# Gated linear attention: decay sums behind the third value tile, keys scaled beside the sixth and seventh

## The chip, the cores and the metric

The kernel runs on one core of one Trainium2 chip. The metric is the device time of one execution in microseconds; the median of several runs is compared.

## The reference

The whole computation is two blocks of a language model on 256 tokens of width 1024 (272 tokens in the second block, which has 16 more in front). All is float32. The change lies in the gated linear attention of the second block: four heads, keys and queries of 128, values of 256, chunks of 64 tokens. Cut to what matters:

```python
q, k, v, r, lr = split(hn @ w_in)             # 512, 512, 1024, 1024, 16 columns
gk = log_sigmoid(lr @ w_gate + b_gate) / 16
...
bcum = cumsum(chunks(gk))                      # decay sums, per chunk of 64 tokens
q_dec = qf * exp(bcum)
k_dec = kf * exp(-bcum)
att = where(causal, q_dec @ k_dec.T, 0)
o_intra = att @ vf
chunk_kv = (kf * exp(b_last - bcum)).T @ vf
decay = exp(b_last)
...                                            # states: S = decay * S + chunk_kv, chunk by chunk
o = o_intra + q_dec @ states
o = rmsnorm(o, g_head) * silu(r)
return o @ w_out
```

## The kernel before

**Weight stream.** All weight matrices are one stream of 514 pieces of 128x1024 float32 (512 KB). SyncE loads them in order into a ring of six slots, each when the piece six before it has been used (semaphore `used`). Each piece is split in two: ScalarE writes the high part (`wh`, L1763), VectorE the remainder (`wl`, L1889). Both engines are written as in-order programs, in which `ahead(b)` splits the piece `b + 5`. Activations are split likewise into `xh` and `xl`. A matrix tile of 128 output rows is 8 x 3 products of 128x128 by 128x272 (L1639: high by high, high by low, low by high), accumulated in one of four banks `acc` of PSUM taken in turn; a bank is free once VectorE has emptied the tile that held it (`acc_used`).

**Order of the stage.** `gla_pe` first opens the low-rank tile (`gla_lr`) and three key tiles together, then computes the gate's arguments (L1020) into `mix[0..2]`, then the fourth key tile and the first three query tiles. Then it waits for `g_ls`, the gate rows, and makes the decay sums: 12 float32 products with a triangle of ones (L1028, 24 products in the trace), four heads into `mix[0..2]` and `stat`. The fourth query tile and the eight value tiles follow. Then come six groups of transposes of the values (L1040; those of the first half need value tiles 1 to 4, those of the second half tiles 5 to 8), three groups of transposes of the scaled keys (L1046, after all twelve multiplies, `g_eq`), and then the chunks: attention products (L1057), state products (L1067), outputs (L1089, L1092), with the eight gate tiles `gla_r` between them.

**ScalarE** (`gla_act`) takes absolute value, exponential and logarithm of the gate's arguments (L1118 to L1125), splits weights ahead, and then, head by head as the decay sums arrive, copies them (L1133) and takes the exponentials of both signs (L1134, L1135). After VectorE's differences it takes the exponential for the state keys (L1140) and the chunk decays (L1141), splits eight weight pieces, and copies the transposes out (L1148, L1152).

**VectorE** (`gla_dve`) empties each tile with `evac` (L1178, L1180), which also marks the bank free and then splits the weight piece five further on. The gate rows `gls` (L1196) stand behind the emptying of the second query tile. After the fourth query tile it waits for the copies of the decay sums and forms differences (L1202 to L1208). The query and key multiplies (L1214 to L1216), three to a head, stand behind the emptying of value tiles 1 to 4.

The order of work is written out by hand on each engine; no planner moves it.

Of the kernel before, what the change touches and what calls it, by code (L numbers as in the profile page):

```python
# [25 lines left out]
ALU = mybir.AluOpType  # L26
# [8 lines left out]
KD = D // P  # L35
# [29 lines left out]
BASE, TILE, SIZE = {}, {}, {}  # L65
# [73 lines left out]
def build(nc, a, out, upto):  # L139

    with ExitStack() as ctx:
        def sb(name, shape, dt=F32):
            return ctx.enter_context(nc.sbuf_tensor(name, shape, dt))

        def sem(name):
            return ctx.enter_context(nc.semaphore(name))
# [3 lines left out]
        xh, xl = sb("xh", [P, KD, L], F32R), sb("xl", [P, KD, L], F32R)  # L150
        sq = sb("sq", [P, KD, L])
        y = sb("y", [P, KD, L])
# [50 lines left out]
        def norm_of(u, post=False):  # L203
            return u if u < 5 else 5 + 2 * (u - 5) + (not post)

        def bank(name, t):
            if name.startswith("ffn") and name.endswith("_a"):
                return (mix + acc)[t % 7]
            if name == "gla_r":
                return mix[t % 2]  # L210
            return mix[2] if name == "swa_q" and t >= 3 else acc[(TILE[name] + t) % 4]
# [228 lines left out]
        def area(n):  # L440
            at["o"] += n
            assert at["o"] <= SCRATCH, at["o"]
            return scr[:, at["o"] - n:at["o"]]
# [372 lines left out]
        def nsa_dve(dve, step, ahead, tail):  # L816
# [153 lines left out]
        gkk = area(1088).rearrange("p (h t) -> p h t", h=4)  # L970
        gq = area(1088).rearrange("p (h t) -> p h t", h=4)
        gk = area(1088).rearrange("p (h t) -> p h t", h=4)
# [11 lines left out]
        gkr, gqr = (tg, ts), (tu, th)  # L984
        g_w, g_tri, g_lr, g_z, g_e, g_ln, g_ls, g_kr, g_b, g_bc, g_qr, g_dif, g_eq = (
            sem("g_" + s) for s in ("w", "tri", "lr", "z", "e", "ln", "ls", "kr", "b", "bc", "qr", "dif", "eq"))
        g_dec, g_v, g_vt, g_vc, g_kt, g_kc, g_r, g_rs, g_att, g_attc, g_kv, g_S, g_o, g_oc = (
            sem("g_" + s) for s in ("dec", "v", "vt", "vc", "kt", "kc", "r", "rs", "att", "attc", "kv", "S", "o", "oc"))
# [26 lines left out]
        def gla_pe(pe, gemm, begin, opening):  # L1015
# [4 lines left out]
                ins = nc.tensor.matmul(mix[n][0:w, :], ry[0:33, s:s + w], gwg[0:33, :], start=True, stop=True)  # L1020
            ins.then_inc(g_z, 1)
            gemm("gla_k", xh, xl, 0, None, first=3)
            gemm("gla_q", xh, xl, 0, None, last=3)
            pe.wait_ge(g_ls, 3)
            pe.wait_ge(g_tri, 2)
            for h in range(4):
                for n, (s, w) in enumerate(TOK):
                    ins = nc.tensor.matmul((mix + [stat])[h][:, s:s + w], gls[0:w, n, P * h:P * h + P], gtri[0:w, 0:w], start=True, stop=True)  # L1028
                ins.then_inc(g_b, 1)
            gemm("gla_q", xh, xl, 0, None, first=3)  # L1030
            gemm("gla_v", xh, xl, 0, None)
            pe.wait_ge(g_bc, 4)
            for n, (s, w) in enumerate(TOK):
                for e in range(2):
# [78 lines left out]
        def gla_act(act, step, ahead, residual):  # L1113
            ahead(BASE["gla_lr"])
            ahead(BASE["gla_k"])
            act.wait_ge(g_z, 1)
            for n, (s, w) in enumerate(TOK):
                nc.scalar.activation(ge[0:w, n, :], mix[n][0:w, :], ACT.Abs).then_inc(g_e, 1)  # L1118
            ahead(BASE["gla_k"] + 1)
            for n, (s, w) in enumerate(TOK):  # L1120
                act.wait_ge(g_e, n + 1)
                nc.scalar.activation(ge[0:w, n, :], ge[0:w, n, :], ACT.Exp, scale=-1.0).then_inc(g_e, 1)
            act.wait_ge(g_e, 6)
            for n, (s, w) in enumerate(TOK):
                nc.scalar.activation(ge[0:w, n, :], ge[0:w, n, :], ACT.Ln, bias=1.0).then_inc(g_ln, 1)  # L1125
            for m in range(2, 4):
                ahead(BASE["gla_k"] + m)
            for m in range(3):
                ahead(BASE["gla_q"] + m)
            for h in range(4):  # L1130
                act.wait_ge(g_b, h + 1)
                src = (mix + [stat])[h][:, 0:L]
                nc.scalar.activation(gb[:, h, :], src, ACT.Copy).then_inc(g_bc, 1)  # L1133
                nc.scalar.activation(gq[:, h, :], src, ACT.Exp, scale=1.0 / 16).then_inc(g_e, 1)  # L1134
                nc.scalar.activation(gk[:, h, :], src, ACT.Exp, scale=-1.0 / 16).then_inc(g_e, 1)  # L1135
                if h == 0:
                    ahead(BASE["gla_q"] + 3)
            act.wait_ge(g_bc, 4)
            act.wait_ge(g_dif, 3)
            nc.scalar.activation(gkk.rearrange("p h t -> p (h t)"), gkk.rearrange("p h t -> p (h t)"), ACT.Exp, scale=1.0 / 16).then_inc(g_e, 1)  # L1140
            nc.scalar.activation(gdec.rearrange("p h t -> p (h t)"), gdec.rearrange("p h t -> p (h t)"), ACT.Exp, scale=1.0 / 16).then_inc(g_dec, 1)  # L1141
            for m in range(KD):
                ahead(BASE["gla_v"] + m)
            for i in range(6):
                n, e = divmod(i, 2)
                act.wait_ge(g_vt, i + 1)
                w = TOK[n][1]
                nc.scalar.activation(gv[0:w, n, 512 * e:512 * e + 512], mix[i % 3][0:w, :], ACT.Copy).then_inc(g_vc, 1)  # L1148
            for n in range(3):
                act.wait_ge(g_kt, n + 1)  # L1150
                w = TOK[n][1]
                nc.scalar.activation(gkt[0:w, n, :], mix[n][0:w, :], ACT.Copy).then_inc(g_kc, 1)  # L1152
            for c, (s, w, n, base) in enumerate(CHUNKS):
                for m in range(2 * c, min(2 * c + 2, KD)):
                    ahead(BASE["gla_r"] + m)
                    act.wait_ge(g_r, m + 1)
                    nc.scalar.activation(sq[:, m, :], sq[:, m, :], ACT.Silu).then_inc(g_rs, 1)
                act.wait_ge(g_o, c + 1)
                nc.scalar.activation(y[:, :, s:s + w], acc[2 + c % 2][:, :].rearrange("p (m t) -> p m t", m=8)[:, :, 0:w], ACT.Copy).then_inc(g_oc, 1)
            act.wait_ge(g_oc, 5)  # L1160
            for m in range(KD):
                nc.scalar.activation(gsq[:, m, :], y[:, m, :], ACT.Square).then_inc(g_sq, 1)
            act.wait_ge(g_mean, 1)
            nc.scalar.activation(groot, mix[0][0:4, 0:L], ACT.Sqrt, scale=4.0, bias=eps[0:4, 0:1]).then_inc(g_root, 1)
            for m in range(KD):
                act.wait_ge(g_f, m + 1)
                nc.scalar.activation(hh[:, m, :], y[:, m, :], ACT.Copy).then_inc(m_hi, 1)
            for m in range(KD):
                residual(6, m, "gla_out")

        def gla_dve(dve, step, ahead, tail):
            def evac(name, m, out_, signal, count, scale=None):

                b = BASE[name] + m
                dve.wait_ge(used, b + 1)
                src = bank(name, m)[:, 0:L]
                if scale is None:
                    ins = nc.vector.tensor_tensor(out_, src, rx[:], ALU.mult)  # L1178
                else:
                    ins = nc.vector.scalar_tensor_tensor(out_, src, scale, rx[:], ALU.mult, ALU.mult)  # L1180
                ins.then_inc(signal, 1)
                dve.wait_ge(signal, count)
                dve.sem_inc(acc_used, 1)
                ahead(b)
# [11 lines left out]
                    nc.vector.scalar_tensor_tensor(gls[0:w, n, :], mix[n][0:w, :], 0.0, ge[0:w, n, :], ALU.min, ALU.subtract).then_inc(g_ls, 1)  # L1196
            for m in range(2, 4):
                evac("gla_q", m, gqr[m // 2][:, m % 2, :], g_qr, m + 1, float(P) ** -0.5)
            dve.wait_ge(g_bc, 4)
            for h in range(4):  # L1200
                v = gb[:, h, META:].rearrange("p (c t) -> p c t", c=4)
# [4 lines left out]
            nc.vector.tensor_tensor(gkk[:, :, 0:META], gb[:, :, META - 1:META].to_broadcast([P, 4, META]), gb[:, :, 0:META],  # L1206
                                    ALU.subtract).then_inc(g_dif, 1)
            nc.vector.tensor_copy(gdec, gb[:, :, META - 1:L:64]).then_inc(g_dif, 1)  # L1208
            for m in range(KD):
                evac("gla_v", m, y[:, m, :], g_v, m + 1)  # L1210
                if m < 4:
                    r, q = gkr[m // 2][:, m % 2, :], gqr[m // 2][:, m % 2, :]
                    dve.wait_ge(g_e, 15)
                    nc.vector.tensor_tensor(gq[:, m, :], gq[:, m, :], q, ALU.mult).then_inc(g_eq, 1)  # L1214
                    nc.vector.tensor_tensor(gk[:, m, :], gk[:, m, :], r, ALU.mult).then_inc(g_eq, 1)
                    nc.vector.tensor_tensor(gkk[:, m, :], gkk[:, m, :], r, ALU.mult).then_inc(g_eq, 1)  # L1216
            dve.wait_ge(mean_ok, norm_of(5) + 1)
            dve.wait_ge(g_dec, 1)

# [47 lines left out]

        mixers["pool_late"][5] = gla_pool_late
        mixers["pool"][5], mixers["pe"][5], mixers["act"][5], mixers["dve"][5] = gla_pool, gla_pe, gla_act, gla_dve

        at["o"] = 0
# [854 lines left out]
```

## Time and profile before

| | |
|---|---|
| median of 3 runs | 1884.06 us |
| lowest, highest | 1879.57, 1891.64 us |
| profiled execution, its own time | 1888.31 us |
| its span in the profile | 1886.1 us |
| TensorE products, busy | 1803.1 us (96%) |
| VectorE, busy | 1240.5 us (66%) |
| ScalarE, busy | 915.4 us (49%) |
| mean granted clock of TensorE | 0.967 |

Times in the profile count from the start of the span, of one execution. The gated linear attention lies between about 965 and 1140 us. A line such as L1639 is that of a helper which all matrix tiles use; tiles are told apart by order and time. TensorE's products are pipelined: each lasts about 0.29 us in the trace, while in a full tile one starts every 0.125 us. A float32 product is two products in the trace.

### The profile page before, as it was taken

To read this page: it belongs to the slowest core of one execution; us is meant where nothing else is said; L and a number is where in the kernel's file an instruction comes from. 1 tells how busy PE (TensorE), PEld (TensorE's weight loads), DVE (VectorE), ACT (ScalarE), POOL (GpSimd) and SP (SyncE) were. 2 spreads that over 40 slices of the span, in tenths; PEclk is the share of its full clock that TensorE was granted. 3 is DMA by queue.
4 is the path that set the end of the run, shared out by engine and by line. 5 is a ranking of instruction groups with operands and counts; after the bars stand their busy time and mean duration, and the time that the engine had idled before them with its cause. 6 is when DMAs were issued, how large, how long until landed. Compare 5 with 4: busy or idle time off the path is not lost.

```text
span 1886.1 us, 32992 instructions
## 1 busy us (share of the span) xinstructions
PE 1803.1 (96%) x13512; PEld 1692.3 (90%) x13512; DVE 1240.5 (66%) x2080; ACT 915.4 (49%) x1587; POOL 114.3 (6%) x150
## 2 busy tenths in 40 slices
PE   6989998999889999999998999999999999899997
PEld 6979996887569998999998869999999998699997
DVE  6867667775777766766556326765577756867664
ACT  7556443542665454444454224544364444645442
POOL 1001004400010001000000011000100000000000
PEclk9999999997899999999998869999999999999999
DMA  4214555541025556555533103555545554126553
GB/s 155 79 45 168 189 183 202 190 143 56 1 69 185 183 190 204 177 174 173 192 133 123 64 26 130 182 171 181 187 146 179 185 199 143 46 95 208 188 192 123
DMA packets 76037, 276.34 MB, mean 147 GB/s; under 512 B 8496, under 2 KB 9520, under 8 KB 75760
## 3 DMA queue, kind: packets, MB, share of 16 engines
q1 hardware_dynamic: 75168, 270.57, 43.1%
q8 instruction: 107, 1.75, 0.4%
q0 software_dynamic: 288, 2.30, 0.3%
q10 hardware_dynamic: 432, 1.38, 0.2%
q14 instruction: 42, 0.34, 0.1%
HBM read 273.16 MB, written 1.05 MB: 145 GB/s over the span
## 4 chain that ended last, share of the span: by engine, by line
PE 87%; DVE 7%; ACT 3%; DMA 2%; issue 1%; ACTq 0%; DVEq 0%
PE acc L1639 43%; PE mix L1639 19%; PE acc L1635 5%; PE mix L265 3%; PE acc L1636 2%; PE acc L1659 2%; DVE wl L1889 2%; DMA arrived<-in_w 1%; PE acc L1089 1%; PE mix L1659 1%; PE stat L1690 1%; PE acc L1092 1%; PE acc L1713 1%; PE mix L1713 1%; DVE xl L1901 1%
## 5 line engine op out<-in xcount | busy, mean ns | idle before, releaser
L1889 DVE TENSOR_TENSOR wl<-arrived,wh 128x1024 fp32r<-128x1024 f32 x514 | 641.3, 1249 | 400.9 <-ACT wh L1763 388.7
L1763 ACT ACTIVATE wh<-arrived 128x1024 fp32r<-128x1024 f32 x514 | 541.9, 1058 | 588.5 <-DMA arrived<-in_w 588.0
L1639 PE MATMUL acc<-xh,wh 128*128 128x256 f32 (+1 forms) x1504 | 429.8, 286 | 0.0
L1639 PE MATMUL acc<-xh,wl 128*128 128x256 f32 (+1 forms) x1504 | 427.4, 284 | 0.0
L1639 PE MATMUL acc<-xl,wh 128*128 128x256 f32 (+1 forms) x1504 | 427.1, 284 | 0.0
L1639 PE MATMUL acc<-hx,wh 128*128 128x256 f32 (+1 forms) x1664 | 302.9, 283 | 0.0
L1639 PEld LDWEIGHTS acc<-xh,wh 128*128 128x128 f32 x1504 | 284.8, 189 | 5.3 <-issue 4.7
L1639 PEld LDWEIGHTS acc<-xh,wl 128*128 128x128 f32 x1504 | 284.9, 189 | 0.0
L1639 PEld LDWEIGHTS acc<-xl,wh 128*128 128x128 f32 x1504 | 283.7, 189 | 0.2
L1639 PE MATMUL mix<-xh,wh 128*128 128x256 f32 (+1 forms) x960 | 275.9, 287 | 0.9 <-DVE wl L1889 0.9
L1639 PE MATMUL mix<-xh,wl 128*128 128x256 f32 (+1 forms) x960 | 274.5, 286 | 0.0
L1639 PE MATMUL mix<-xl,wh 128*128 128x256 f32 (+1 forms) x960 | 274.2, 286 | 0.0
L1639 PEld LDWEIGHTS acc<-hx,wh 128*128 128x128 f32 x1664 | 257.6, 188 | 0.4 <-issue 0.4
L1639 PE MATMUL acc<-hx,wl 128*128 128x256 f32 (+1 forms) x832 | 236.0, 284 | 0.0
L1639 PEld LDWEIGHTS mix<-xh,wh 128*128 128x128 f32 x960 | 183.0, 191 | 2.4 <-DVE wl L1889 1.1
L1639 PEld LDWEIGHTS mix<-xh,wl 128*128 128x128 f32 x960 | 183.1, 191 | 0.0
L1639 PEld LDWEIGHTS mix<-xl,wh 128*128 128x128 f32 x960 | 182.3, 190 | 0.1
L1635 PE MATMUL acc<-hx,wh 128*128 128x512 f32 x416 | 148.3, 400 | 10.2 <-DVE wl L1889 9.2
L1639 PEld LDWEIGHTS acc<-hx,wl 128*128 128x128 f32 x832 | 156.3, 188 | 0.0
L1636 PE MATMUL acc<-hx,wl 128*128 128x256 f32 x416 | 117.3, 282 | 0.0
L1635 PEld LDWEIGHTS acc<-hx,wh 128*128 128x128 f32 x416 | 78.9, 190 | 30.1 <-DVE wl L1889 10.5
L1636 PEld LDWEIGHTS acc<-hx,wl 128*128 128x128 f32 x416 | 79.3, 191 | 0.0
(414 smaller groups left out, 2233.6 us busy)
## 6 DMA issues: line engine op xcount, KB each, us to landing
arrived<-in_w SPq DMA_DIRECT2D x514, 512.0 KB, 3.3
scr<-in_cmp_w POOLq DMA_DIRECT2D x1, 2048.0 KB, 8.9
x<-in_x ACTq DMA_DIRECT2D x2, 544.0 KB, 8.1
out<-x SPq DMA_DIRECT2D x8, 128.0 KB, 1.8
par<-in_par ACTq DMA_DIRECT2D x1, 259.0 KB, 4.2
scr<-in_positions POOLq DMA_DIRECT2D x1, 128.0 KB, 7.1
scr<-in_cmp_w POOLq DMA_DIRECT2D x1, 32.0 KB, 10.6
scr<-in_w_gate POOLq DMA_DIRECT2D x1, 32.0 KB, 3.0
```

What stands on the lines that cost most here:

```text
L265: ins = nc.tensor.matmul(mix[1 + j % 2][:, 0:SEQ], cdiag[:, j % 2, n, :], cu[:, j - 1, s:s + SEQ], start=(n == 0), stop=(n == PE_TAPS - 1))
L1089: ins = nc.tensor.matmul(dst, gv[base:base + w, n, 256 * h + P * v:256 * h + P * v + P], gatt[base:base + w, c % 2, h, 0:w], start=True, s ...
L1092: ins = nc.tensor.matmul(dst, gS[(c - 1) % 2][h][:, P * v:P * v + P], gq[:, h, s:s + w], start=False, stop=True)
L1635: nc.tensor.matmul(bank(name, t)[:, 0:2 * SEQ], wh[:, h.slot, w], hx[:, :, k, META:], start=(k == 0), stop=False)
L1636: ins = nc.tensor.matmul(bank(name, t)[:, 0:SEQ], wl[:, h.slot, w], hh[:, k, META:], start=False, stop=(k == kt - 1))
L1639: ins = nc.tensor.matmul(bank(name, t)[:, 0:L - c], w_part[:, h.slot, w], v_part[:, k, c:], start=(k == 0 and w_part is wh and v_part is h ...
L1659: nc.tensor.matmul(bank(name, t)[:, 0:L - c], w_part[:, slot, k * P:(k + 1) * P], hi[:, k, c:], start=(k == 0 and w_part is wh), stop=False)
L1690: ins = nc.tensor.matmul(stat[:, 0:L - c], ones[:], sq[:, k, c:], start=(k == 0), stop=(k == KD - 1))
L1713: ins = nc.tensor.matmul(bank(name, t)[:, 0:L - c], w_part[:, slot, w], v_part[:, k, c:], start=(k == 0 and w_part is wh and v_part is xh) ...
L1763: nc.scalar.activation(wh[:, h.slot, :], raw(h.slot), ACT.Copy).then_inc(w_hi, 1)
L1889: nc.vector.tensor_tensor(wl[:, h.slot, :], raw(h.slot), wh[:, h.slot, :].bitcast(F32), ALU.subtract).then_inc(w_lo, 1)
L1901: nc.vector.scalar_tensor_tensor(xl[:, k, c:], x[:, k, c:], col(NEXT_GAIN[u], k), xh[:, k, c:].bitcast(F32), ALU.mult, ALU.subtract).then_ ...
```

## The change

On TensorE the decay sums stand behind the third value tile instead of the third query tile: the fourth query tile and value tiles 1 to 3 now come ahead of them. ScalarE splits three more weight pieces ahead of the decay exponentials (and splits the next behind the first head), and fewer behind. On VectorE value tiles 1 to 3 are emptied ahead of the wait for the decay sums, and the twelve multiplies stand in two sets of six behind the emptying of value tiles 6 and 7 instead of in four sets of three behind tiles 1 to 4.

```diff
--- before.py
+++ after.py
@@ -1020,15 +1020,15 @@
                 ins = nc.tensor.matmul(mix[n][0:w, :], ry[0:33, s:s + w], gwg[0:33, :], start=True, stop=True)
             ins.then_inc(g_z, 1)
             gemm("gla_k", xh, xl, 0, None, first=3)
-            gemm("gla_q", xh, xl, 0, None, last=3)
+            gemm("gla_q", xh, xl, 0, None)
+            gemm("gla_v", xh, xl, 0, None, last=3)
             pe.wait_ge(g_ls, 3)
             pe.wait_ge(g_tri, 2)
             for h in range(4):
                 for n, (s, w) in enumerate(TOK):
                     ins = nc.tensor.matmul((mix + [stat])[h][:, s:s + w], gls[0:w, n, P * h:P * h + P], gtri[0:w, 0:w], start=True, stop=True)
                 ins.then_inc(g_b, 1)
-            gemm("gla_q", xh, xl, 0, None, first=3)
-            gemm("gla_v", xh, xl, 0, None)
+            gemm("gla_v", xh, xl, 0, None, first=3)
             pe.wait_ge(g_bc, 4)
             for n, (s, w) in enumerate(TOK):
                 for e in range(2):
@@ -1125,8 +1125,10 @@
                 nc.scalar.activation(ge[0:w, n, :], ge[0:w, n, :], ACT.Ln, bias=1.0).then_inc(g_ln, 1)
             for m in range(2, 4):
                 ahead(BASE["gla_k"] + m)
-            for m in range(3):
+            for m in range(4):
                 ahead(BASE["gla_q"] + m)
+            for m in range(2):
+                ahead(BASE["gla_v"] + m)
             for h in range(4):
                 act.wait_ge(g_b, h + 1)
                 src = (mix + [stat])[h][:, 0:L]
@@ -1134,12 +1136,12 @@
                 nc.scalar.activation(gq[:, h, :], src, ACT.Exp, scale=1.0 / 16).then_inc(g_e, 1)
                 nc.scalar.activation(gk[:, h, :], src, ACT.Exp, scale=-1.0 / 16).then_inc(g_e, 1)
                 if h == 0:
-                    ahead(BASE["gla_q"] + 3)
+                    ahead(BASE["gla_v"] + 2)
             act.wait_ge(g_bc, 4)
             act.wait_ge(g_dif, 3)
             nc.scalar.activation(gkk.rearrange("p h t -> p (h t)"), gkk.rearrange("p h t -> p (h t)"), ACT.Exp, scale=1.0 / 16).then_inc(g_e, 1)
             nc.scalar.activation(gdec.rearrange("p h t -> p (h t)"), gdec.rearrange("p h t -> p (h t)"), ACT.Exp, scale=1.0 / 16).then_inc(g_dec, 1)
-            for m in range(KD):
+            for m in range(3, KD):
                 ahead(BASE["gla_v"] + m)
             for i in range(6):
                 n, e = divmod(i, 2)
@@ -1196,6 +1198,8 @@
                     nc.vector.scalar_tensor_tensor(gls[0:w, n, :], mix[n][0:w, :], 0.0, ge[0:w, n, :], ALU.min, ALU.subtract).then_inc(g_ls, 1)
             for m in range(2, 4):
                 evac("gla_q", m, gqr[m // 2][:, m % 2, :], g_qr, m + 1, float(P) ** -0.5)
+            for m in range(3):
+                evac("gla_v", m, y[:, m, :], g_v, m + 1)
             dve.wait_ge(g_bc, 4)
             for h in range(4):
                 v = gb[:, h, META:].rearrange("p (c t) -> p c t", c=4)
@@ -1206,14 +1210,19 @@
             nc.vector.tensor_tensor(gkk[:, :, 0:META], gb[:, :, META - 1:META].to_broadcast([P, 4, META]), gb[:, :, 0:META],
                                     ALU.subtract).then_inc(g_dif, 1)
             nc.vector.tensor_copy(gdec, gb[:, :, META - 1:L:64]).then_inc(g_dif, 1)
-            for m in range(KD):
+
+            def decayed(m):
+                r, q = gkr[m // 2][:, m % 2, :], gqr[m // 2][:, m % 2, :]
+                dve.wait_ge(g_e, 15)
+                nc.vector.tensor_tensor(gq[:, m, :], gq[:, m, :], q, ALU.mult).then_inc(g_eq, 1)
+                nc.vector.tensor_tensor(gk[:, m, :], gk[:, m, :], r, ALU.mult).then_inc(g_eq, 1)
+                nc.vector.tensor_tensor(gkk[:, m, :], gkk[:, m, :], r, ALU.mult).then_inc(g_eq, 1)
+
+            for m in range(3, KD):
                 evac("gla_v", m, y[:, m, :], g_v, m + 1)
-                if m < 4:
-                    r, q = gkr[m // 2][:, m % 2, :], gqr[m // 2][:, m % 2, :]
-                    dve.wait_ge(g_e, 15)
-                    nc.vector.tensor_tensor(gq[:, m, :], gq[:, m, :], q, ALU.mult).then_inc(g_eq, 1)
-                    nc.vector.tensor_tensor(gk[:, m, :], gk[:, m, :], r, ALU.mult).then_inc(g_eq, 1)
-                    nc.vector.tensor_tensor(gkk[:, m, :], gkk[:, m, :], r, ALU.mult).then_inc(g_eq, 1)
+                if m in (5, 6):
+                    decayed(2 * m - 10)
+                    decayed(2 * m - 9)
             dve.wait_ge(mean_ok, norm_of(5) + 1)
             dve.wait_ge(g_dec, 1)
```

## Rows read from the trace of the kernel before

**Rows 1.** The page: busy time of TensorE and VectorE, and the weights' high part

```profile
PE 1803.1 (96%) x13512; PEld 1692.3 (90%) x13512; DVE 1240.5 (66%) x2080; ACT 915.4 (49%) x1587; POOL 114.3 (6%) x150
...
L1763 ACT ACTIVATE wh<-arrived 128x1024 fp32r<-128x1024 f32 x514 | 541.9, 1058 | 588.5 <-DMA arrived<-in_w 588.0
```

**Rows 2.** Waits, 993 to 1050 us: who waited for whom, us, times, longest

```profile
PE mix L1028 <- DVE scr L1196: 5.4, 1, 5.4
...
PE mix L1040 <- ACT scr L1148: 0.4, 1, 0.4
```

**Rows 3.** Busy us by engine in 2 us; granted clock, transfer share and GB/s last

```profile
992.00:994.00 2.00, 1.04 (x9) 0.82 (x7) 1.85 (x3) 1.58 (x3) 0.00 (x0) 1.00 0.35 133
...
996.00:998.00 2.00, 0.00 (x0) 0.00 (x0) 2.00 (x4) 0.00 (x0) 0.00 (x0) 0.50 0.00 0
...
1008.00:1010.00 2.00, 2.00 (x13) 2.00 (x13) 0.00 (x0) 0.00 (x0) 0.00 (x0) 0.68 0.00 0
...
1040.00:1042.00 2.00, 1.89 (x15) 1.68 (x16) 0.22 (x1) 1.98 (x2) 0.00 (x0) 1.00 0.00 0
...
1044.00:1046.00 2.00, 2.00 (x11) 2.00 (x10) 0.77 (x3) 0.00 (x0) 0.00 (x0) 0.50 0.00 0
...
1058.00:1060.00 2.00, 2.00 (x14) 1.65 (x12) 1.06 (x2) 0.43 (x1) 0.00 (x0) 1.00 0.21 39
...
1068.00:1070.00 2.00, 2.00 (x6) 1.54 (x6) 0.00 (x0) 1.29 (x2) 0.00 (x0) 0.50 0.00 0
...
1102.00:1104.00 2.00, 2.00 (x8) 1.63 (x7) 0.00 (x0) 0.11 (x1) 0.00 (x0) 0.50 0.00 0
```

**Rows 4.** Chain that ended last, 965 to 1110 us: start us, us, what

```profile
998.45 5.13 PE mix L1028 x18
...
1005.27 26.05 PE acc L1639 x192
...
1031.33 3.26 DMA arrived<-in_w
...
1040.11 0.35 PE acc L1057 x8
1040.46 1.05 PE mix L1067 x4
...
1059.05 0.36 PE acc L1092 x2
...
1067.71 2.00 PE mix L1067 x4
...
1103.32 0.62 PE acc L1092 x2
```

**Rows 5.** Timeline of VectorE: start us, us, what [idle before <-releaser]

```profile
995.38 1.23 DVE L1889 TENSOR_TENSOR wl<-arrived,wh 128x1024 fp32r<-128x1024 f32 x1
...
1011.89 1.09 DVE L1204 TENSOR_TENSOR scr<-scr 128x256 f32<-128x256 f32 x3
...
1018.03 0.43 DVE L1178 TENSOR_TENSOR y<-acc,rx 128x272 f32<-128x272 f32 x1
1018.61 1.23 DVE L1889 TENSOR_TENSOR wl<-arrived,wh 128x1024 fp32r<-128x1024 f32 x1
1019.75 0.43 DVE L1214 TENSOR_TENSOR scr<-scr,tu 128x272 f32<-128x272 f32 x1
...
1020.81 0.43 DVE L1178 TENSOR_TENSOR y<-acc,rx 128x272 f32<-128x272 f32 x1
...
1034.36 0.44 DVE L1178 TENSOR_TENSOR y<-acc,rx 128x272 f32<-128x272 f32 x1 [0.50 <-PE acc L1639]
```

**Rows 6.** Timeline of ScalarE, decay exponentials

```profile
1000.24 0.40 ACT L1133 ACTIVATE scr<-mix 128x272 f32<-128x272 f32 x1 [5.74 <-PE mix L1028]
...
1005.30 0.40 ACT L1133 ACTIVATE scr<-stat 128x272 f32<-128x272 f32 x1
...
1013.63 1.11 ACT L1140 ACTIVATE scr<-scr 128x1088 f32<-128x1088 f32 x1 [7.35 <-DVE scr L1208]
```

## The prediction

> **What bounds the kernel now.** The page comes first. TensorE is busy for 1803.1 of the 1886.1 us, 96%, and VectorE for 66% [rows 1], so a local edit pays only where TensorE stands still, or where it runs below its full clock. The stage of the change is then read in four views, and each has one thing to show.
>
> The waits between 993 and 1050 us give the places where TensorE stands. The largest is 5.4 us ahead of L1028, the decay sums, until VectorE has the gate rows (L1196) ready. The second that matters is small, 0.4 us in the value transposes for ScalarE's copies [rows 2]. The decay sums begin at 998.45, so TensorE has stood since 993.04, when the third query tile ended.
>
> The granted clock in stretches of 2 us shows a second price. It is 1.00 (2.4 GHz) when the third query tile ends and 0.50 (1.2 GHz) from 996 us on. It comes back within the stretch from 1008 to 1010, where its mean is 0.68 [rows 3]. A split of that stretch at 0.5 and 1.0 puts the return near 1009.3. So TensorE stood still, the clock fell during that, and all the decay sums ran at half clock without raising it. Only the tile behind them ended it.
>
> The chain of waits gives durations. The decay sums, 24 products, took 6.82 us, from 998.45 to 1005.27. Behind them came the fourth query tile and value tiles 1 to 7, 192 products in 26.05 us with no idle [rows 4]. Up to 1009.3 these ran at half clock: 4.03 us that do 2.0 us of full-clock work. So 8 tiles are 24.04 us, 3.0 us each at full clock. Value tile 7 ends at 1031.32 and tile 8 at about 1034.3.
>
> The timelines of VectorE and ScalarE tell who is late next: how long one value tile with its keys keeps VectorE, and when the last value tile is taken [rows 5, 6].
>
> **The change, part by part.** All times are of the profiled execution.
>
> *Products put ahead of the decay sums.* Fourth query tile and value tiles 1 to 3 now fill the stop: 4 x 3.0 = 12.0 us from 993.04, so to 1005.1. Can they run there? Their low weights are cut by VectorE behind the key and query tiles. The cut for tile 3 is the last of the three, at 995.38 for 1.2 us [rows 5], while these tiles start at 996.0, 999.0 and 1002.1. The accumulator that tile 3 takes was the third query tile's, emptied just before 998.9 behind the gate rows. Nothing there stops TensorE. The gate rows have been ready since 998.45, so the sums start without a stop. Gain: 5.4 us.
>
> *Decay sums at the full clock.* No row shows them there. They lie between half of 6.82, 3.4 us, and no gain, 6.8. The nearest rows are other small float32 products at both clocks: four of L1067 took 2.00 us at half clock and 1.05 at full, and a pair of L1092 took 0.62 and 0.36 [rows 4], in stretches whose clocks are shown [rows 3]. The ratios are 1.90 and 1.72, so the sums take 3.6 to 4.0. I take 3.8: gain 3.0 us, end at 1008.9. [...]
>
> *The tile behind the sums.* Its 4.03 us at half clock become 2.0: gain 2.0 us. Five value tiles follow: 1008.9 + 15.0 = 1023.9, against 1034.3 before. Up to here the gain is 5.4 + 3.0 + 2.0 = 10.4 us.
>
> *ScalarE.* It now cuts weights for value tiles 5, 6 and 7 ahead of the decay exponentials. Weights have landed 3.26 us after their slot is free [rows 4] and the cut takes 1.06 [rows 1]. The last slot comes free when value tile 1 ends, at 999.0, so the third cut ends near 1003.4, ahead of the first decay head (about 1006.0). No delay. Its copy of the fourth head ended 5.46 us after the first began (1000.24 to 1005.70), a weight cut and a table load among them [rows 6], so now at 1011.5. VectorE forms the differences and ScalarE takes their exponential 1.74 us after VectorE began (1011.89 to 1013.63) [rows 5, 6], now at 1013.2. VectorE then empties value tile 4, until 1013.7, and its accumulator is next wanted by tile 8 at 1020.9. So the whole decay chain has 7 us of cover; beyond that TensorE would stop for the excess.
>
> *Keys scaled behind value tiles 6 and 7.* The twelve multiplies take 0.35 us each as before (three from 1019.75 to 1020.81), an evacuation 0.58 and a cut 1.14 [rows 5]. Before, they lay one set to a tile, 2.78 us against a tile of 3.0, and VectorE had caught up when tile 8 ended: it emptied it at 1034.36. Now tile 6 ends at 1017.9; VectorE empties it; its cut waits for weights whose slot came free at 1014.9: + 3.3 + 1.1 = 1019.3. Cut until 1020.4, six multiplies until 1022.6, tile 7 emptied and the next cut until 1024.3, six multiplies until 1026.4. Only then comes the emptying of tile 8, which TensorE ended at 1023.9. It is 2.5 us late. Queued behind it is the second transpose group on TensorE, behind which are the other four, the key transposes, and ScalarE's copies of each. Before, the first attention product came 1040.11 - 1034.36 = 5.75 us after that emptying began, with 0.40 of TensorE waiting for ScalarE [rows 2, 4, 5]. That 0.40 was ScalarE held by a weight cut; it is over by 1025.3 now and drops out. So attention begins at 1026.4 + 5.35 = 1031.8, against 1040.11: **gain 8.3 us**. Of the 10.4 us, 2.1 are given back before the transposes.
>
> What follows (chunks, gate tiles, output) has the same order and the same waits, and shifts as a whole. No transfer is added or moved on any queue; SyncE's follow the tiles.
>
> The sum against the profiled execution: 1886.1 - 8.3 = 1877.8 of span, 1888.31 - 8.3 = 1880.0 of time. That execution lies 4.3 us above the median of the runs, 1884.06, so the forecast for the median is **1875.8 us**, 0.44% less. One per cent, about what a measurement of this kernel can tell from no change, is 19 us.
>
> **A rule against it.** During the transposes before, 1034 to 1040, the granted clock stayed 1.00; the fall came behind them and behind the first attention and state products, and slowed the first gate tile (stretches 1040 and 1044) [rows 3]. The Trainium skill, "TensorE: Matmul & The Clock Gate", Part 4: PE-mode transpose, says that the full clock does not engage for transposes. By it the stop that now opens in front of them would weigh more; it is worked out as rival 2 below.
>
> **Rivals.**
>
> 1. *The clock falls in the decay sums.* They did not raise it before [rows 3], and other small float32 products stood ahead of each later fall (1044, 1068). For it: 3.8 us of nothing else. Against: they now come straight behind tiles at full clock, without a stop. If it falls early in them and lasts into value tile 4, the 3.0 and the 2.0 us are lost: gain 3.3, time 1880.8. If it falls at their end, it costs one tile, some 1.5 to 2 us.
>
> 2. *The clock falls in the new stop.* TensorE has done one transpose group when it stops for 2.4 us, half of the stop that brought it down before. Then the 5.35 us of further transposes and copies (at most 5.35 more, none if ScalarE sets their pace; half taken), the state products (L1067 nearly doubles: 0.95 more for each of two sets) and the attention products (some 0.7 by the ratio of L1092) run at half clock: 2.7 + 1.9 + 0.7 = 5.3 us. Gain 3.0, time 1881.1.
>
> 3. *It does nothing: the stop moves.* The tiles put forward would have to wait for weights or accumulators for 5 us. The last of their cuts, at 995.38 [rows 5], speaks against it. Should VectorE, held by the gate rows, pass each on late, gain 2, time 1882.
>
> 4. *Slower: the half clock stays through the chunks.* Between attention and the output, small products alternate with single gate tiles, and the clock dips (1044, 1068) and returns. If the earlier fall of rival 2 were not ended by the first gate tile, as it was before within some 3 us, each further microsecond at half clock costs half of one. From 17 us more at half clock on, the gain is gone; with 28 us, gain 8.3 - 14 = -5.7, time 1889.8. Against it: one tile brought the clock back at 1009.3.
>
> **Chances.** Forecast 0.50, rival 1 0.17, rival 2 0.20, rival 3 0.05, rival 4 0.08. The forecast's own range is 1871 to 1880: sums at 3.4 to 4.0 us, the late emptying at 1 to 3.5, and the scatter of a median, whose three runs lay at 1879.57 to 1891.64. The whole range reaches over rivals 1 to 3: 1869 to 1885. Faster by over 1% (below 1865.2) would need twice all that is at stake, 10.4 us: 0.02. Slower by over 1% is the far end of rival 4: 0.02. Within 1%: 0.96.
>
> **What would show it.** Right: no wait in front of L1028, granted clock 1.00 from 993 to about 1024, L1028 near 3.8 us in all, the emptying of value tile 8 (L1178) over 2 us behind its last product with TensorE waiting for it in the transposes, attention 8 us earlier. Wrong: a clock of 0.50 in the sums or the transposes, or a wait of value tiles 1 to 3 for L1889.

## The result and the profile after

| | before | after |
|---|---|---|
| median | 1889.02 us (12 runs) | 1880.78 us (12 runs) |
| lowest, highest | 1879.57, 1895.41 us | 1878.59, 1889.39 us |
| profiled execution, its own time | 1888.31 us | 1879.66 us |
| its span | 1886.1 us | 1876.3 us |

The ratio of the mean times is 0.9968, with a 95% interval of 0.9955 to 0.9982: the changed kernel is faster by 0.32%, about 6 us (3.4 to 8.5). The prediction stood at 1875.8 us, 8.3 under the median of the three runs shown then. Nine more runs put the median of the kernel before at 1889.02 instead of 1884.06; so the level of the forecast was some 5 us too low from its start, and the difference of the two medians is 8.2 us.

The page after, span and engines; 5.3 us of TensorE's busy time are gone (against [rows 1]).

```profile
span 1876.3 us, 32992 instructions
...
PE 1797.8 (96%) x13512; PEld 1687.6 (90%) x13512; DVE 1240.5 (66%) x2080; ACT 916.0 (49%) x1587; POOL 109.5 (6%) x150
```

The waits of the stage (who waited for whom: us in total, times, longest). The 5.4 us ahead of the decay sums [rows 2] are no longer there. In their place stand 2.4 us in the value transposes, for the emptying of value tile 8. VectorE waits for weights for 11.7 us. (VectorE's line for the weights is now L1898, that of the evacuations L1180, that of the sums L1029.)

```profile
DVE wl L1898 <- ACT wh L1772: 11.7, 4, 5.3
...
PE mix L1040 <- DVE y L1180: 2.4, 1, 2.4
```

The chain of waits (start us, us, what). The key tile, four query tiles and three value tiles run through, 192 products; the sums follow at once, in 2.88 + 0.96 = 3.84 us against 6.82 [rows 4].

```profile
980.98 2.93 PE mix L1020 x6
983.90 24.41 PE acc L1648 x192
1008.31 2.88 PE mix L1029 x18
1011.20 0.96 PE stat L1029 x6
```

Busy time by engine in stretches of 2 us; the last three figures of a row are the granted clock, the transfer share and GB/s. The clock is 1.00 ahead of the sums, in them and behind them, where it had been 0.50 [rows 3]. It is 0.50 from 1030 on, behind the stop (the row from 1028 shows TensorE with nothing to do), and back within the stretch from 1032. The next fall stands at 1064 to 1067.6, among the chunks.

```profile
996.00:998.00 2.00, 2.00 (x18) 2.00 (x17) 1.85 (x4) 1.25 (x2) 0.00 (x0) 1.00 0.38 119
...
1010.00:1012.00 2.00, 2.00 (x16) 1.70 (x15) 0.00 (x0) 1.99 (x4) 0.00 (x0) 1.00 0.47 182
...
1028.00:1030.00 2.00, 0.00 (x0) 0.00 (x0) 2.00 (x6) 1.08 (x2) 0.00 (x0) 1.00 0.80 260
1030.00:1032.00 2.00, 1.91 (x10) 1.68 (x11) 1.26 (x2) 0.59 (x1) 0.00 (x0) 0.50 0.01 2
1032.00:1034.00 2.00, 2.00 (x14) 1.96 (x13) 0.00 (x0) 1.54 (x3) 0.00 (x0) 0.64 0.00 0
1034.00:1036.00 2.00, 1.45 (x13) 1.02 (x10) 0.00 (x0) 2.00 (x5) 0.00 (x0) 1.00 0.00 0
...
1066.00:1068.00 2.00, 2.00 (x12) 2.00 (x12) 1.15 (x3) 0.00 (x0) 0.00 (x0) 0.61 0.00 0
```

The timeline of VectorE shows how value tile 8 comes late. Emptying of tile 4 at 1016.27, then 1.95 us of waiting for weights; tile 6 emptied at 1021.52, cut, six multiplies from 1023.65; tile 7 emptied at 1025.77 (TensorE had ended it at about 1024.2), cut, six multiplies from 1027.49; tile 8 emptied at 1029.60. Before, tile 8 was emptied as soon as it was there [rows 5].

```profile
1016.27 0.43 DVE L1180 TENSOR_TENSOR y<-acc,rx 128x272 f32<-128x272 f32 x1
1018.65 1.23 DVE L1898 TENSOR_TENSOR wl<-arrived,wh 128x1024 fp32r<-128x1024 f32 x1 [1.95 <-ACT wh L1772]
...
1021.52 0.43 DVE L1180 TENSOR_TENSOR y<-acc,rx 128x272 f32<-128x272 f32 x1
...
1023.65 0.43 DVE L1217 TENSOR_TENSOR scr<-scr,tu 128x272 f32<-128x272 f32 x1
...
1025.77 0.43 DVE L1180 TENSOR_TENSOR y<-acc,rx 128x272 f32<-128x272 f32 x1
...
1027.49 0.43 DVE L1217 TENSOR_TENSOR scr<-scr,th 128x272 f32<-128x272 f32 x1
...
1029.60 0.43 DVE L1180 TENSOR_TENSOR y<-acc,rx 128x272 f32<-128x272 f32 x1
```

And the timeline of TensorE: one transpose group, the stop, five groups in 3.96 us, the key transposes, attention.

```profile
1027.12 0.60 PE L1040 MATMUL mix<-ident,y 128*16 128x128 f32 x4
1030.09 3.96 PE L1040 MATMUL mix<-ident,y 128*16 128x128 f32 x20 [2.37 <-DVE y L1180]
...
1036.29 0.35 PE L1057 MATMUL acc<-scr 128*16 128x16 f32 x8 [0.84 <-ACT scr L1154]
```

Two distances and their sum make the kernels comparable, as each profile begins the stage at another time. G runs from the first gate product (L1020) to the first transpose, T from there to the first attention product (L1057).

| | G | T | G + T |
|---|---|---|---|
| before | 977.81 to 1034.16: 56.35 | to 1040.11: 5.95 | 62.30 |
| after | 980.98 to 1027.12: 46.14 | to 1036.29: 9.17 | 55.31 |

So G gained 10.2 us and T lost 3.2: 7.0 us at the attention products.

From there to the sums of squares (L1100) the work is unchanged, but took 72.8 us in the profile before (1040.11 to 1112.90) and 66.7 after (1036.29 to 1103.04). The two stretches differ in the granted clock, 0.83 against 0.91, the third figure from the end of each row. First the kernel before:

```profile
977.81:1040.11 62.30, 55.53 (x378) 51.22 (x379) 33.12 (x53) 33.86 (x52) 0.00 (x0) 0.89 0.39 132
1040.11:1112.90 72.79, 71.23 (x408) 61.87 (x409) 21.51 (x37) 16.27 (x25) 0.32 (x1) 0.83 0.17 58
```

Then the changed kernel:

```profile
980.98:1036.29 55.31, 52.10 (x379) 48.36 (x379) 32.84 (x53) 34.32 (x52) 0.00 (x0) 0.97 0.43 149
1036.29:1103.04 66.75, 65.19 (x409) 56.85 (x410) 21.49 (x37) 16.27 (x25) 0.32 (x1) 0.91 0.19 64
```

6.0 us of the 9.8 by which the two spans differ come from there, 7.0 from the stretch ahead of it, and 3.2 were lost ahead of the stage. These are differences of two single executions; the 12 runs say 6 us in all.

### The profile page after: what moved, and what is told of

Same layout as the page of the kernel before. It is cut to its first block, busy times and chain, and to the rows that moved or that the text cites. A ratio compares the mean times of both kernels' runs of the same rounds, so it can differ in the third digit from the quotient of the medians.

```text
span 1876.3 us, 32992 instructions
## 1 busy us (share of the span) xinstructions
PE 1797.8 (96%) x13512; PEld 1687.6 (90%) x13512; DVE 1240.5 (66%) x2080; ACT 916.0 (49%) x1587; POOL 109.5 (6%) x150
## 4 chain that ended last, share of the span: by engine, by line
PE 88%; DVE 7%; ACT 2%; DMA 2%; issue 1%; DVEq 0%; SPq 0%; ACTq 0%
PE acc L1648 43%; PE mix L1648 19%; PE acc L1644 5%; PE mix L265 3%; PE acc L1645 2%; PE acc L1668 2%; DMA arrived<-in_w 2%; DVE wl L1898 1%; PE acc L1089 1%; PE mix L1668 1%; PE stat L1699 1%; PE acc L1722 1%; DVE xl L1910 1%; PE acc L1092 1%; PE mix L1722 1%
## 5 line engine op out<-in xcount | busy, mean ns | idle before, releaser
L1898 DVE TENSOR_TENSOR wl<-arrived,wh 128x1024 fp32r<-128x1024 f32 x514 | 639.4, 1245 | 395.8 <-ACT wh L1772 383.7
```

The source lines that it names most:

```text
L1898: nc.vector.tensor_tensor(wl[:, h.slot, :], raw(h.slot), wh[:, h.slot, :].bitcast(F32), ALU.subtract).then_inc(w_lo, 1)
```

## The experiments

Eight more kernels were run, each 6 to 12 times; each ratio is to runs of the kernel before that were made beside it. G and T are read in each profile as above. C is the distance behind them, from the first attention product to the first sums of squares. In four profiles (the three that have the sums behind another tile, and the one with all multiplies behind tile 7) the clock fell already at the gate products, which makes G 3.1 us longer; T is clear of it. The last section shows that fall.

| kernel | G | T | C | ratio to before (95%) |
|---|---|---|---|---|
| before | 56.35 | 5.95 | 72.79 | 1 |
| after | 46.14 | 9.17 | 66.75 | 0.9968 (0.9955 to 0.9982) |
| before_filled | 51.62 | 5.86 | 71.40 | 0.9979 (0.9965 to 0.9994) |
| keys_alone | 54.93 | 10.22 | 66.66 | 1.0020 (1.0003 to 1.0036) |
| behind_v1 | 49.26 | 5.99 | 69.39 | 0.9962 (0.9947 to 0.9978) |
| behind_v2 | 49.22 | 5.96 | 71.57 | 0.9949 (0.9930 to 0.9969) |
| sets_3457 | 46.14 | 6.83 | 70.90 | 0.9951 (0.9936 to 0.9967) |
| after_filled | 46.14 | 7.62 | 71.02 | 0.9952 (0.9936 to 0.9969) |
| sets_6666 | 49.28 | 11.66 | 68.29 | 0.9982 (0.9967 to 0.9997) |
| behind_v5 | 49.24 | 12.29 | 71.54 | 0.9988 (0.9966 to 1.0010) |

The work in C is the same in all ten kernels, yet C ran from 66.7 to 72.8 us. In seven profiles the clock fell 1.6 to 3.3 us behind the first attention product. In after and keys_alone, where it had fallen in the transposes and come back there, it did not, and these have the two shortest C. The row of 1038 in after_filled shows such a fall:

```profile
1038.00:1039.00 1.00, 1.00 (x9) 0.88 (x8) 0.04 (x1) 0.00 (x0) 0.00 (x0) 0.50 0.00 0
```

In the changed kernel the same microsecond is at 1.00:

```profile
1038.00:1039.00 1.00, 1.00 (x11) 0.67 (x9) 0.00 (x0) 0.39 (x1) 0.00 (x0) 1.00 0.00 0
```

So G and T show what an order of work does up to the attention products, in one execution each; they do not show what the whole kernel gains. Whether C follows from what stands ahead of it, or differs from one execution to the next, no run tells. The twelve runs of the changed kernel alone have mean granted clocks of 0.963 to 0.972 over the whole execution, and the slower ones have the lower clocks.

**before_filled: the first stop filled, nothing moved.**

```diff
+            for n in range(43):
+                nc.tensor.matmul(stat[:, 0:L], xh[:, 0, 0:P], xh[:, n % KD, :], start=True, stop=True)
             pe.wait_ge(g_ls, 3)
```

> The kernel before, with 43 products of 128x128 by 128x272 that nobody reads ahead of the wait for the gate rows, about 5.4 us of work in the place of the 5.4 us stop; nothing is moved. It takes the clock's part of the gain by itself. Theory of the prediction: the clock stays at 1.00, the sums take 3.8 us instead of 6.8 and the tile behind them 3.0 instead of 4.0 to 5, the distance from the first gate product to the first attention product is 62.3 - 5.0 = 57.3 us, the time some 5 us lower. Rival (the sums pull the clock down by themselves, filled stop or not): sums at half clock, 62.3 us and no change of the time.

The chain of waits (start us, us, what): the fourth key and three query tiles, the 43 products, the first 18 of the sums, the 8 tiles behind.

```profile
984.22 12.31 PE acc L1641 x96
996.53 5.38 PE stat L1025 x43
...
1001.93 2.96 PE mix L1030 x18
...
1005.85 24.23 PE acc L1641 x192
```

The sums took 3.92 us, from 1001.93 to 1005.85, and the 8 tiles 24.2 us instead of 26.05 [rows 4]. G + T fell from 62.30 to 57.48, by 4.8 us; 5.0 were expected. The ratio gives 4 us (1.1 to 6.6). As nothing else is changed, this is the clock's part of the gain: it is shown that the half clock came of the stop and not of the sums. Over all ten profiles, the clock fell in the two that have this 5.4 us stop, before and keys_alone. In the other eight, which have no stop there, it was 1.00 ahead of the sums and in them.

**keys_alone: only the multiplies moved.**

```diff
             for m in range(KD):
                 evac("gla_v", m, y[:, m, :], g_v, m + 1)
-                if m < 4:
-                    ...                       # three multiplies for head m
+                if m in (5, 6):
+                    decayed(2 * m - 10)
+                    decayed(2 * m - 9)
```

> The kernel before with only the multiplies moved: six behind value tile 6, six behind tile 7, decay sums where they were. Theory of the prediction: value tile 8 is emptied 2 to 2.5 us late, TensorE waits 2.4 us for it in the transposes, and half clock there may add about 1 us, so first gate product to first attention product 64.4 to 66 us against 62.3, the time 2 to 4 us higher. Rival (VectorE has caught up by tile 8 when the decay chain is not moved): emptied at once, 62.3 us.

TensorE's timeline, first transposes to attention:

```profile
1035.59 0.60 PE L1040 MATMUL mix<-ident,y 128*16 128x128 f32 x4
1039.57 4.02 PE L1040 MATMUL mix<-ident,y 128*16 128x128 f32 x20 [3.38 <-DVE y L1178]
...
1045.81 0.35 PE L1057 MATMUL acc<-scr 128*16 128x16 f32 x8 [0.84 <-ACT scr L1152]
```

T is 10.22 us instead of 5.95, the stop 3.4 us (2.4 were expected), and the five groups behind it took 4.02 us. The time rose by 0.20% (0.03 to 0.36), some 4 us. G + T is 65.15, inside what was expected, but in part by luck: the stop was 1.0 us longer than expected, and G is 1.4 us shorter than before because the half clock ended sooner, near 1008.9, 0.8 us into the fourth query tile, where in the profile before it held for 4.0 us of that tile and the next. So the second half of the change is a loss by itself: 4.3 us in T, and in the times by an interval that only just leaves out 1. G + T + C alone would not have shown it: it was 131.81 us here against 135.09 before, as C was the shortest of all.

**sets_3457 and behind_v1, behind_v2: the multiplies spread out.** First the sets behind value tiles 4, 5, 6 and 8, with the sums left behind the third tile:

```diff
-                if m in (5, 6):
-                    decayed(2 * m - 10)
-                    decayed(2 * m - 9)
+                if m in (3, 4, 5, 7):
+                    decayed((3, 4, 5, 7).index(m))
```

> The changed kernel with the twelve multiplies in sets of three behind value tiles 4, 5, 6 and 8 instead of six behind 6 and six behind 7; the decay sums stay behind the third value tile. Theory of the prediction (the place of the multiplies alone makes the emptying of value tile 8 late): emptied within 0.3 us of its end, no stop of 2.4 us in the transposes, first gate product to first attention product 52 to 52.5 us against 55.3. Rival (VectorE is late through the whole decay chain, wherever the multiplies stand): the stop stays at 1.5 us or more, 54 us or more.

```profile
1028.43 0.60 PE L1040 MATMUL mix<-ident,y 128*16 128x128 f32 x4
1029.93 1.04 PE L1040 MATMUL mix<-ident,y 128*16 128x128 f32 x8 [0.90 <-DVE y L1180]
1031.19 1.58 PE L1040 MATMUL mix<-ident,y 128*128 128x128 f32 x12 [0.22 <-ACT scr L1150]
1032.94 1.48 PE L1046 MATMUL mix<-ident,scr 128*16 128x128 f32 x12 [0.17 <-DVE scr L1219]
1035.26 0.35 PE L1057 MATMUL acc<-scr 128*16 128x16 f32 x8 [0.85 <-ACT scr L1154]
```

The place of the multiplies is most of it: T fell from 9.17 to 6.83. G + T is 52.97, where 52 to 52.5 was expected: a stop of 0.90 us is left where 0.3 at most was expected, and 0.17 us ahead of the key transposes for the last multiply. VectorE began the first multiply at 1021.1, behind the decay chain and a wait for weights, and one tile with its multiplies takes it 2.78 us against TensorE's 3.0: it can't win back much in four tiles. Here the rival had a part, of 0.9 us.

In behind_v1 the sums stand one tile behind the fourth query tile:

```diff
-            gemm("gla_v", xh, xl, 0, None, last=3)
+            gemm("gla_v", xh, xl, 0, None, last=1)
...
-            gemm("gla_v", xh, xl, 0, None, first=3)
+            gemm("gla_v", xh, xl, 0, None, first=1)
...
-                if m in (5, 6):
-                    decayed(2 * m - 10)
-                    decayed(2 * m - 9)
+                if 2 <= m < 6:
+                    decayed(m - 2)
```

ScalarE's and VectorE's loops are cut at the same tile.

> The decay sums stand behind the first value tile instead of the third, and the twelve multiplies stand one set of three behind each of value tiles 3 to 6. Measured from the first gate product (L1020) to the first attention product (L1057), which took 62.3 us before and 55.3 us after the change. Theory of the prediction (the 5.4 us stop is filled by two tiles as well as by four, and the late emptying of value tile 8 costs what the second stop shows, 2.4 us and some half clock in the transposes behind it): no wait ahead of the decay sums, sums 3.8 us, value tile 8 emptied within 0.2 us of its end, no half clock in the transposes, 52 us, so 3.3 us under the changed kernel. Rival (two tiles are too few, as the gate rows or the decay chain come late): a stop of 1 us or more ahead of the sums or in the value tiles, 54 to 56 us. Rival (the second stop hides work that is needed anyway, ScalarE's copies): 55 us, as in the changed kernel.

```profile
1029.62 1.74 PE L1040 MATMUL mix<-ident,y 128*16 128x128 f32 x12
1031.80 1.58 PE L1040 MATMUL mix<-ident,y 128*128 128x128 f32 x12 [0.44 <-ACT scr L1148]
...
1035.61 0.35 PE L1057 MATMUL acc<-scr 128*16 128x16 f32 x8 [0.87 <-ACT scr L1152]
```

No stop for value tile 8: T is 5.99, that of the kernel before. Two tiles cover the wait for the gate rows as well as four. G + T was 55.25 where 52 was expected; 3.1 of it is the early fall of the clock, without which it would be 52.1. behind_v2 differs by one tile more ahead of the sums (`last=2`, `first=2`, `if 3 <= m < 7: decayed(m - 3)`).

> The decay sums behind the second value tile, one set of three multiplies behind each of value tiles 4 to 7. Theory (three tiles cover the stop, and one set to a tile is as fast as TensorE's tile): no stop ahead of the sums, tile 8 emptied within 0.7 us of its end, first gate product to first attention product 52 to 52.7 us. Rival (the gain hangs on how many tiles are ahead of the sums): a value between that of one tile and of three with the multiplies evenly placed, off 52.5 by over 0.7 us.

T was 5.96, with a stop of 0.65 us inside it (it takes the place of the wait for ScalarE's copies), G + T 55.18, or 52.1 without the early fall. One, two or three value tiles ahead make no difference in G once the early fall is taken off; only the multiplies' places make one, in T. The ratios of these three kernels, 0.9962, 0.9949 and 0.9951, all lie under that of the changed kernel, but their intervals overlap with its own. T shows that their transposes reach the attention products 2.3 to 3.2 us sooner. That the kernels are faster is not shown: their C is 2.6 to 4.8 us longer than the changed kernel's, so G + T + C is 124.64, 126.75 and 123.87 against 122.06 (the first two with 3.1 us of early fall in them).

**after_filled: the second stop filled.**

```diff
                     ins.then_inc(g_vt, 1)
+                    if i == 0:
+                        pe.wait_ge(acc_used, TILE["gla_v"] + 5)
+                        for f in range(19):
+                            nc.tensor.matmul(bank("gla_v", 4)[:, 0:L], xh[:, 0, 0:P], xh[:, f % KD, :], start=True, stop=True)
```

> The changed kernel with 19 products of 128x128 by 128x272 that nobody reads behind the first group of value transposes, 2.4 us of work in the place of the second stop, written to an emptied accumulator. Theory (the half clock in the transposes after the change comes of the 2.4 us stop in front of them): granted clock 1.00 through the transposes, the 20 products behind the stop take 2.9 us instead of 3.96, first gate product to first attention product 54 us against 55.3, time about 1 us lower. Rival (the transposes themselves bring the clock down): half clock there as before, 55.3 us.

```profile
1028.04 0.60 PE L1040 MATMUL mix<-ident,y 128*16 128x128 f32 x4
1028.39 2.64 PE L1045 MATMUL acc<-xh 128*128 128x272 f32 x19
1030.94 2.48 PE L1040 MATMUL mix<-ident,y 128*16 128x128 f32 x20
1033.27 1.52 PE L1050 MATMUL mix<-ident,scr 128*16 128x128 f32 x12
1035.66 0.35 PE L1061 MATMUL acc<-scr 128*16 128x16 f32 x8 [0.86 <-ACT scr L1158]
```

The 20 transposes behind the filling took 2.48 us instead of 3.96, at a granted clock of 1.00, and T is 7.62 instead of 9.17. So 1.5 us of the second stop's price in T was the half clock, and the transposes alone did not bring it down while they ran. But the clock then fell near 1037.9, behind the first attention product, where it did not in the changed kernel, and C is 4.3 us longer. For the whole kernel no gain of the filling is shown: the intervals of 0.9952 and 0.9968 overlap.

**sets_6666: twice the cause.** `if m == 6: for h in range(4): decayed(h)`.

> The changed kernel with all twelve multiplies behind value tile 7. It doubles the suspected cause of the second stop. Theory (each multiply that stands ahead of the emptying of value tile 8 and behind the emptying of tile 7 makes it later by 0.35 us, less what VectorE waited for weights): tile 8 emptied 1.4 us later than in the changed kernel, the stop in the transposes 3.8 us instead of 2.4, first gate product to first attention product 56.7 us, 57.7 with more half clock. Rival (VectorE catches up while it would wait for weights): stop of 2.4 us as before, 55.3 us.

```profile
1034.62 4.44 PE L1040 MATMUL mix<-ident,y 128*16 128x128 f32 x20 [3.72 <-DVE y L1180]
...
1041.96 0.35 PE L1057 MATMUL acc<-scr 128*16 128x16 f32 x8 [0.83 <-ACT scr L1154]
```

The stop is 3.72 us (3.8 expected), 1.35 more than in the changed kernel, and T 11.66 us: 2.5 more. The rest, 1.1 us, is half clock that lasted through the key transposes too (2.28 us for them instead of 1.5). G + T is 60.94, or 57.8 without the early fall, where 56.7, or 57.7 with more half clock, was expected.

**behind_v5: the sums 6 us later** (`last=5`, `first=5`, multiplies as in the changed kernel).

> The decay sums behind the fifth value tile, multiplies six behind tile 6 and six behind tile 7 as in the changed kernel. It moves the sums 6 us nearer to the end of the value tiles and tests how much of the decay chain (copies, differences, exponential, multiplies) is covered. Theory (VectorE's order decides: the chain ends later by the two tiles, less the 2 to 4 us that VectorE waited): sums still without a stop ahead and at 3.8 us, value tile 8 emptied 4 to 5 us after its end, stop in the transposes 4.4 us, first gate product to first attention product 57.5 to 59 us. Rival (the chain is covered by the remaining three tiles): 55.3 us as in the changed kernel.

```profile
1034.89 4.44 PE L1040 MATMUL mix<-ident,y 128*16 128x128 f32 x20 [4.57 <-DVE y L1180]
...
1042.01 0.35 PE L1057 MATMUL acc<-scr 128*16 128x16 f32 x8 [0.83 <-ACT scr L1154]
```

The stop is 4.57 us (4.4 expected), T 12.29, G + T 61.53, or 58.4 without the early fall, where 57.5 to 59 was expected. The sums had no wait ahead of them, nor had the tiles behind. So the decay chain has cover against a stop of TensorE's tiles, but on VectorE the multiplies and tile 8 queue behind it, and the times no longer show a gain: 0.9988, with an interval that holds 1.

## Why the prediction was right or wrong

*The first stop and the sums' place.* Right. The tiles put forward ran without a wait, and the 5.4 us went.

*The clock in the sums.* Right in size, not in one reading: that only the tile behind the sums ended the half clock holds for the profile before, but in keys_alone it ended almost with the sums. The size: 3.84 us, where 3.8 was taken; before_filled gives 4.8 us for the clock's whole part, where 3.0 + 2.0 stood. Exact halving would have given 3.4; the ratio of 6.82 to 3.84 is 1.78, between the 1.90 of L1067 and the 1.72 of L1092. The gain in front of the transposes was 10.2 us where 10.4 was worked out. Rival 1 fell: in no profile did the clock fall in the sums or in the tile behind them.

*What is given back.* The emptying of tile 8 was put at 1026.4; the stage began 3.17 us later in the profile after, so at 1029.6, where it stands. The stop was 2.37 us for 2.4. The step that failed is the next one, the way from that emptying to the first attention product. The sum took it at 5.35 us, all at the full clock; it measured 6.69 (1029.60 to 1036.29), as most of the 20 transposes ran at half clock. So what is given back was 2.1 us in the sum and measured 3.2 (T 9.17 against 5.95). The half clock there, which was held as rival 2 with one chance in five, came, and cost 1.5 us of T by after_filled. Without it T is 7.62, 1.7 more than before. That the new stop was only half as long as the old one was a weak reason for the full clock: before, the clock was down from 996 on, at most 3 us into the stop [rows 3]. Rival 2 was over-priced in turn: 5.3 us for 1.5, since the clock was back by the key transposes and the state products ran at 1.00.

*What follows.* It was to shift as a whole. It did not: C was 72.8 us before and 66.7 after, with the granted clock at 0.83 and 0.91. The sum had no term for this, and its cause stays open.

*The rule on transposes.* The Trainium skill, "TensorE: Matmul & The Clock Gate", Part 4: PE-mode transpose, has the full clock not engage for them. The traces do not agree: behind the filling 20 transposes and the key transposes ran at 1.00; behind the stop it was 0.50 under most of 20 transposes, and came back during them. Whether the transposes have a part in the falls behind the first attention product, which seven profiles have, no run tried.

*The level.* The forecast was built on the median of three runs, 1884.06, which nine more moved by 5 us. The sum put the profiled execution 4.3 us above the median of the runs; with twelve runs its 1888.31 lies 0.7 us below it. The measured time, 1880.78, is 5 us above the value forecast and 0.8 above the forecast's own range, 1871 to 1880; only the wider one over the rivals, 1869 to 1885, holds it. This base is the larger part of the miss: taken from 1889.02, the forecast gain gives 1880.7.

*The size in the times.* 8.3 us were forecast, 7.0 measured at the attention products, 6 (3.4 to 8.5) by the ratio. That the two medians differ by 8.2, nearly the forecast, is luck: the part of it that the sum describes came to 7.0. It was said that 1% is about what a measurement can tell; with 12 runs a side 0.15% could be told, so "faster, by less than 1%" was measurable and was the case.

*Rivals 3 and 4.* Rival 3 fell with the first step. Rival 4 was not seen; the granted clock among the chunks was 0.91 in the profile after, higher than before.

## What to carry to other kernels

A stop of TensorE can cost twice: its own length, and half of the time that passes before the clock is back, which was nearly as much here (4.8 us to 5.4). Not every stop does: that of 0.8 us ahead of the gate products brought the half clock in four profiles of ten. Fill a stop with work that is ready; two tiles did what four did. And when a group of operations is put later on an in-order engine, look at what the end of the stage takes from that engine: the twelve multiplies cost VectorE the same everywhere, but packed in front of the last emptying they gave back a third of the gain. A profile of one execution shows such a cost up to where the clock next falls; behind that, compare many runs.

## What was not expected of the hardware

The clock can fall in one execution and not in another at the same instructions. Up to the gate products TensorE has the same order of work in all ten kernels, and a stop of 0.8 us stands ahead of these products in all ten. In four of ten profiles the clock fell there. This is behind_v2, the stop first:

```profile
980.06 3.60 PE L1020 MATMUL mix<-scr,ry 33*16 33x512 f32 x6 [0.80 <-DVE ry L1189]
```

Then busy time by engine and the granted clock (third figure from the end) in three stretches:

```profile
980.00:982.00 2.00, 1.94 (x5) 0.64 (x6) 1.68 (x3) 0.67 (x1) 0.00 (x0) 1.00 0.72 236
982.00:989.00 7.00, 7.00 (x27) 5.57 (x26) 1.86 (x3) 5.28 (x8) 0.00 (x0) 0.51 0.29 120
989.00:1035.00 46.00, 44.73 (x350) 43.05 (x349) 29.45 (x48) 27.82 (x44) 0.00 (x0) 1.00 0.45 149
```

Seven microseconds at 0.51 cost G 3.1 us, as much as the whole second stop. The same small float32 products ran at the full clock or at the half for their whole length, and what preceded them decided: the sums took 6.82 us at 0.50 behind the stop, 3.92 at 1.00 behind the filling, and 3.84 at 1.00 behind the tiles. Why the gate products lose the clock in some executions and not in others stays open; no run tried it.
